# Scattering the weights of tile 1 in three parts (64, 32 and 32 tokens) in place of two halves

## The diff under test

Tile 1's tokens are split as 64, 32 and 32. In a part of 32, the 128 partitions hold 32 tokens four times, so that 32 picks of each copy are 32 dots. The middle part's weights are scattered as soon as its dots are done (8 quads, one-hots on ScalarE), and 8 quads remain after the last dot (one-hots on VectorE), with 4 diagonals in place of 8. The ring of the middle part has 6 slots, that of the last 5. The one-hots lie in another buffer.

```diff
-UT0, UT1, UT2, UP = 6, 7, 6, 3
+UT0, UT1, UT2, UT3, UP = 6, 7, 6, 5, 3
-ND, DG = 8, 2
+ND, DG = 4, 2
-HP = P // 2
-HQ = QUADS // 2
+PARTS = ((0, 64), (64, 32), (96, 32))
+NP = len(PARTS)
+LASTQ = PARTS[-1][0] // QT
...
-        U = [ring(0, UT0), ring(W_AT + P * P, 2) + [fifth] + ring(0, 4), [fifth] + ring(0, 4) + [xn1]]
+        U = [ring(0, UT0), ring(W_AT + P * P, 2) + [fifth] + ring(0, 4), [sixth, fifth] + ring(0, 4),
+             ring(0, 4) + [fifth]]
...
-                for hf in range(2):
-                    for pp, pc, op, oc in quadrants(hf):
+                for part in range(NP):
+                    for pp, pc, op, oc in blocks_of(part):
                         sp.dma_start(idx_p[pp, pc], idx1[op, oc]).then_inc(s["ld_idx"], 16)
...
 # scalar engine
-                gelu_half(L, 0)
-                turned_half(L, 0)
-                for q in range(HQ):
-                    one_hots(L, QUADS + q)
-                    if q:
-                        spread_out(L, 1, q - 1)
-                spread_out(L, 1, HQ - 1)
-                gelu_half(L, 1)
-                turned_half(L, 1)
-                for q in range(HQ):
-                    if q % (HQ // ND) == 0:
-                        diagonal(L, q // (HQ // ND))
-                    spread_out(L, 1, HQ + q)
+                for part in range(NP - 1):
+                    gelu_part(L, part)
+                    turned_part(L, part)
+                    first, w = PARTS[part]
+                    for q in range(first // QT, (first + w) // QT):
+                        one_hots(L, QUADS + q)
+                        if q * QT > first:
+                            spread_out(L, 1, q - 1)
+                    spread_out(L, 1, (first + w) // QT - 1)
+                gelu_part(L, NP - 1)
+                turned_part(L, NP - 1)
+                for q in range(LASTQ, QUADS):
+                    if q % 2 == 0:
+                        diagonal(L, (q - LASTQ) // 2)
+                    spread_out(L, 1, q)
...
 # vector engine
                         if j == PH + PH // 2 and k == 12:
-                            weigh_half(L, 0)
-                weigh_half(L, 1)
-                for q in range(HQ, QUADS):
+                            weigh_part(L, 0)
+                        if j == PH + 3 * PH // 4 and k == 8:
+                            weigh_part(L, 1)
+                weigh_part(L, NP - 1)
+                for q in range(LASTQ, QUADS):
                     one_hots(L, q)
...
 # tensor engine
-            def duplicate(L, hf):
+            def duplicate(L, part):
...
-                pe.wait_ge(s["dot_done"], L * NDOT + ND0 + hf * HP - (0 if hf else 3))
+                pe.wait_ge(s["dot_done"], L * NDOT + ND0 + PARTS[part][0] - (0 if part else 3))
                 for n in range(4):
-                    ins = mm(psum[n][:, :], sel[:, hf], xn1[:, n * BANK:(n + 1) * BANK], start=True, stop=True)
+                    ins = mm(psum[n][:, :], sel[:, part], xn1[:, n * BANK:(n + 1) * BANK], start=True, stop=True)
                 ins.then_inc(s["dup_ready"], 1)
...
                     if q == QUADS - 7:
                         duplicate(L, 1)
                     spread(L, 0, q)
-                turn_half(L, 0)
-                for q in range(HQ):
+                turn_part(L, 0)
+                for q in range(PARTS[1][0] // QT):
+                    if q == 12:
+                        duplicate(L, 2)
                     spread(L, 1, q)
-                turn_half(L, 1)
-                for q in range(HQ):
-                    spread(L, 1, HQ + q)
-                    if q % (HQ // ND) == HQ // ND - 1:
-                        diagonal(L, q // (HQ // ND))
+                turn_part(L, 1)
+                for q in range(PARTS[1][0] // QT, LASTQ):
+                    spread(L, 1, q)
+                turn_part(L, 2)
+                for q in range(LASTQ, QUADS):
+                    spread(L, 1, q)
+                    if q % 2:
+                        diagonal(L, (q - LASTQ) // 2)
```

More of the change, by code:

```diff
@@ L69 @@
 QUADS = P // QT
-HP = P // 2
-HQ = QUADS // 2
-NSEL = 2 * P + HP + 2
+PARTS = ((0, 64), (64, 32), (96, 32))
+NP = len(PARTS)
+LASTQ = PARTS[-1][0] // QT
+NSEL = NP * P + sum(w + P // w for _, w in PARTS[:2])
 W_AT, V_AT, VD_AT, T_AT = 8192, 0, 4096, 40960
@@ L144, in hybrid_encoder @@
         xn1 = carve(D)
-        oh1 = carve(2, QT, P)
-        oh2 = carve(2, QT, P)
+        sixth = carve(D)
         fifth = carve(D)
@@ L149, in hybrid_encoder @@
         gates_p = carve(P)
-        w_p = carve(2, P)
+        w_p = carve(NP, P)
         sel_all = carve(NSEL)
-        sel = sel_all[:, 0:2 * P].rearrange("p (a b) -> p a b", a=2)
-        gather_rows = sel_all[:, 2 * P:2 * P + HP]
-        of_half = sel_all[:, 2 * P + HP:NSEL]
+        sel = sel_all[:, 0:NP * P].rearrange("p (a b) -> p a b", a=NP)
+        fold, of_block, at_sel = {}, {}, NP * P
+        for _, wid in PARTS[:2]:
+            fold[wid] = sel_all[:, at_sel:at_sel + wid]
+            of_block[wid] = sel_all[:, at_sel + wid:at_sel + wid + P // wid]
+            at_sel += wid + P // wid
         def ring(at, n):
             return [arena[:, at + i * D:at + (i + 1) * D] for i in range(n)]
-        U = [ring(0, UT0), ring(W_AT + P * P, 2) + [fifth] + ring(0, 4), [fifth] + ring(0, 4) + [xn1]]
+        U = [ring(0, UT0), ring(W_AT + P * P, 2) + [fifth] + ring(0, 4), [sixth, fifth] + ring(0, 4),
+             ring(0, 4) + [fifth]]
         UX = ring(UT0 * D, 2) + [gB[:, :]]
@@ L190, in hybrid_encoder @@
         vdense = carver(VD_AT, W_AT)(DR, VD)
-        goh1 = gB[:, 0:2 * QT * P].rearrange("p (b i n) -> p b i n", b=2, i=QT)
-        goh2 = gB[:, 2 * QT * P:4 * QT * P].rearrange("p (b i n) -> p b i n", b=2, i=QT)
+        oh1 = gB[:, 0:2 * QT * P].rearrange("p (b i n) -> p b i n", b=2, i=QT)
+        oh2 = gB[:, 2 * QT * P:4 * QT * P].rearrange("p (b i n) -> p b i n", b=2, i=QT)
         poolw = carver(W_AT, ARENA)(4, 4, BANK)
@@ L266, in hybrid_encoder, with blocks_of, part_of, u_place @@
         u_got = [[ctx.enter_context(nc.semaphore(f"u{t}_got{i}")) for i in range(n)] for t, n in enumerate((UT0, UT1))]
-        u_got.append(u_got[1][2:] + [ctx.enter_context(nc.semaphore("u2_got"))])
+        u_got.append([ctx.enter_context(nc.semaphore("u2_got"))] + u_got[1][2:])
+        u_got.append(u_got[1][3:] + [u_got[1][2]])
         ux_got = [ctx.enter_context(nc.semaphore(f"ux_got{i}")) for i in range(UP)]
[L270 to L282, removed]
+        def blocks_of(part):
+            first, w = PARTS[part]
+            return [(slice(b * w, (b + 1) * w), slice(first, first + w),
+                     slice(first, first + w), slice(b * w, (b + 1) * w)) for b in range(P // w)]
+        N_BLOCKS = sum(P // w for _, w in PARTS)
+        def part_of(hk):
+            return max(i for i, (first, _) in enumerate(PARTS) if first <= hk)
+        def u_place(x, d):
+            return (0, d % UT0) if x == 0 else (1, d % UT1) if x == 1 else \
+                (2, 0) if x == 2 and d % UT2 == 0 else (1, (d % UT2 + 1) if x == 2 else 3 + d % UT3 if d % UT3 < 4 else 2)
+        def u_landed(L, x, d):
+            t0 = [u_place(0, i) for i in range(ND0)]
+            t1 = [u_place(i + 1, j) for i, (_, w) in enumerate(PARTS) for j in range(w)]
+            upto = d + 1 if x == 0 else ND0 + (PARTS[x - 1][0] if x else 0) + d + 1
+            order, place = t0 + t1, u_place(x, d)
+            return L * order.count(place) + order[:upto].count(place)
         def turn_bank(o, t, q):
@@ L299, in hybrid_encoder @@
         vd_got = [ctx.enter_context(nc.semaphore(f"vd_got{i}")) for i in range(DR)]
[L301 to L304, removed]
+        gathered = [(0, hk) for hk in range(LAST_T0)]
+        for i in range(HK - LAST_T0):
+            gathered += [(1, i), (0, LAST_T0 + i)]
+        gathered += [(1, hk) for hk in range(HK - LAST_T0, HK)]
         NV = len(gathered) - ND
@@ L427, in _, with unfold @@
                 sp.wait_ge(s["idx_ready"], ROUTES * (L + 1))
-                for hf in range(2):
-                    for pp, pc, op, oc in quadrants(hf):
+                for part in range(NP):
+                    for pp, pc, op, oc in blocks_of(part):
                         sp.dma_start(idx_p[pp, pc], idx1[op, oc]).then_inc(s["ld_idx"], 16)
                 sp.wait_ge(s["gates_ready"], L + 1)
-                for hf in range(2):
-                    for pp, pc, op, oc in quadrants(hf):
+                for part in range(NP):
+                    for pp, pc, op, oc in blocks_of(part):
                         sp.dma_start(gates_p[pp, pc], gates1[op, oc]).then_inc(s["ld_gates"], 16)
[L436 to L443, removed]
+                def unfold(part):
+                    sp.wait_ge(s["w_ready"], (NP + 1) * L + part + 2)
+                    for pp, pc, op, oc in blocks_of(part):
+                        sp.dma_start(wv[op, 1, oc], w_p[pp, part, oc]).then_inc(s["ld_wv"], 16)
+                for part in range(NP - 1):
```

(114 more changed lines are left out.)

## The computation

```python
def block(args):
    xt, e, g = args                       # 128 tokens, their 128 experts, their gates
    act = jax.nn.gelu(jnp.einsum('tkd,td->tk', u[e], xt), approximate=False)
    return jnp.einsum('tk,tkd->td', g * act, v[e])
```

## Baseline

| | us |
|---|---|
| time before, median of 3 runs (3006.53 to 3009.94) | 3009.53 |
| the profiled execution, its own time | 3007.43 |
| its span | 3005.6 |
| TensorE / VectorE busy | 2319.2 (77%) / 2130.7 (71%) |
| ScalarE / GpSimd busy | 824.9 (27%) / 1081.7 (36%) |
| chain of waits: DMA / TensorE / VectorE | 45% / 27% / 20% |
| a gather of `u`, issue to landing, median | 12.3 |
| a gather of `v`, issue to landing, median | 13.8 to 13.9 |

### Profiler output for the unedited kernel

How to read it: one execution, slowest core, us unless ns; L and a number is a source line. 1 busy time by engine, 2 the same in 40 slices (tenths; PEclk the granted TensorE clock), 3 DMA queues, 4 the chain that set the end, 5 groups by cost and what they waited for, 6 DMA issues and landing times.

```text
span 3005.6 us, 26389 instructions
## 1 busy us (share of the span) xinstructions
PE 2319.2 (77%) x9174; PEld 1707.0 (57%) x9174; DVE 2130.7 (71%) x3110; ACT 824.9 (27%) x2109; POOL 1081.7 (36%) x1028
## 2 busy tenths in 40 slices
PE   8999999778873332799999888788443419999996
PEld 4686545677862332566665557778432316666654
DVE  1242122799999989856666768989998997566667
ACT  1242120112228986100000021212298941000000
POOL 0000000523334333444456624323333334444665
PEclk8999999889985555899999998999755559999998
DMA  5333235899999999899999969999999998999999
GB/s 215 140 112 140 112 116 234 344 413 412 390 389 420 421 416 421 301 410 409 409 409 409 409 265 417 408 411 378 388 421 416 417 420 293 410 409 409 409 409 360
DMA packets 196883, 1058.78 MB, mean 352 GB/s; under 512 B 23952, under 2 KB 24592, under 8 KB 123664
## 3 DMA queue, kind: packets, MB, share of 16 engines
q0 software_dynamic: 147456, 805.37, 66.1%
q1 hardware_dynamic: 49296, 251.74, 21.2%
HBM read 1054.53 MB, written 2.10 MB: 352 GB/s over the span
## 4 chain that ended last, share of the span: by engine, by line
DMA 45%; PE 27%; DVE 20%; issue 3%; POOL 3%; ACT 2%; DVEq 0%; SPq 0%; ACTq 0%; POOLq 0%
DMA arena<-pvg,idx_all 20%; DMA arena<-pu,ints 14%; DVE arena L1311 10%; DMA xnT<-pvg,idx_all 7%; PE bank L1496 7%; DMA arena<-pu,idx_all 4%; PE bank L1581 3%; DVE h L1351 3%; PE bank L1784 3%; PE bank L1733 2%; PE low L1698 2%; PE bank L1791 1%; PE bank L1837 1%; PE low L1687 1%; POOL xnT L543 1%
## 5 line engine op out<-in xcount | busy, mean ns | idle before, releaser
L1311 DVE CUSTOM_DVE_ANT_0 arena<-arena,low 128x2048 f32<-128x2048 f32 x418 | 944.5, 2285 | 93.0 <-DMA arena<-pu,ints 39.9
L1858 PE MATMUL low<-arena 128*128 128x512 f32 x2048 | 901.7, 600 | 31.2 <-DMA arena<-pvd 30.6
L1858 PEld LDWEIGHTS low<-arena 128*128 128x128 f32 x2048 | 601.6, 296 | 331.1 <-DMA arena<-pvd 68.5
L527 POOL DMA_INDIRECT arena<-pu,idx_all x200 | 222.7, 1113 | 862.5 <-DVE idx_all L1280 567.1
L1351 DVE SCALAR_TENSOR_TENSOR h<-arena,cst,h 128x1024 f32<-128x1024 f32 x248 | 318.0, 1285 | 163.8 <-DMA arena<-pvg,idx_all 163.1
L1351 DVE SCALAR_TENSOR_TENSOR h<-xnT,cst,h 128x1024 f32<-128x1024 f32 x248 | 317.6, 1285 | 163.5 <-DMA xnT<-pvg,idx_all 162.3
L1837 PE MATMUL bank<-arena 128*128 128x128 f32 x768 | 194.9, 434 | 294.5 <-ACT arena L846 294.5
L543 POOL DMA_INDIRECT arena<-pvg,idx_all x256 | 280.6, 1096 | 242.9 <-DVE h L1351 177.6
L543 POOL DMA_INDIRECT xnT<-pvg,idx_all x256 | 280.5, 1096 | 238.6 <-DVE h L1351 178.0
L1837 PEld LDWEIGHTS bank<-arena 128*128 128x128 f32 x768 | 167.8, 322 | 322.4 <-ACT arena L846 321.4
L569 ACT ACTIVATE h<-low 128x512 f32<-128x512 f32 x8 | 4.3, 589 | 938.6 <-PE low L1858 938.6
(11 more groups left out here) (256 smaller groups left out, 2182.6 us busy)
## 6 DMA issues: line engine op xcount, KB each, us to landing
arena<-pvd SPq DMA_DIRECT2D x256, 512.0 KB, 6.8
arena<-w_proj SPq DMA_DIRECT2D x22, 2048.0 KB, 7.8
arena<-wq SPq DMA_DIRECT2D x16, 2048.0 KB, 11.9
arena<-w_out SPq DMA_DIRECT2D x9, 2048.0 KB, 7.7
gB<-gains SPq DMA_DIRECT2D x4, 1024.0 KB, 10.1
arena<-pu,ints POOLq DMA_INDIRECT x256, 12.3
xnT<-pvg,idx_all POOLq DMA_INDIRECT x256, 13.8
arena<-pvg,idx_all POOLq DMA_INDIRECT x256, 13.9
```

The costliest lines, as they stand in the source:

```text
L527: nc.gpsimd.indirect_dma_start(U[t][slot], None, pu[L], bass.IndirectOffsetOnAxis(idx_p[:, d:d + 1] if t else row(n), 0)).then_inc(u_got[t ...
L1311: vec.tensor_tensor_reduce(out=u, in0=u, in1=low[:, :] if staged else xns[0], scale=1.0, scalar=0.0, op0=ALU.mult, op1=ALU.add, accum_out= ...
L1858: ins = mm(psum[2 * t + c][:, 0:VH], W[t][:, :, n], vdense[:, n % DR, c * VH:(c + 1) * VH], start=False, stop=n == NK - 1)
```

## Timing with the edit

The edit cost 1.1% of the run time.

| | before | after |
|---|---|---|
| time, median (lowest to highest) | 3008.68 (3006.53 to 3009.94) | 3041.45 (3037.4 to 3044.38) |
| profiled execution: its time / span | 3007.43 / 3005.6 | 3044.38 / 3042.6 |
| ScalarE busy | 824.9 | 896.2 |
| VectorE busy | 2130.7 | 2114.9 |

The ratio is 1.0112, 95% interval 1.0099 to 1.0125: the changed kernel is 1.1% slower. The profiled execution is the slowest of its four, so the traces differ by 37.0 us and the medians by 32.8.

What follows compares the result with a forecast made beforehand. It took the DMA engines to bound tile 1's last 64 dots and the hand-over to v. Per layer 19 to 21 us lost, 9.4 gained, 1 for index pieces: 11 slower, 22 in all, 3032 us, 8 in 10 between 3016 and 3045.

Steps and rivals of the forecast that it cites:

- Direction and time: Whole kernel: slower, at 3032 us; chance of slower 0.87, of faster 0.07, of within 0.2% 0.06.
- Four fewer diagonals and eight fewer quads, 14.5 us off each layer: Hand-over from last dot to first addition of v: four of eight steps go, 3.6 x 4 = 14.5 us off.
- Four more gathered rows in the DMA-bound phase, 5 us back: After the hand-over: four more rows of 0.52 MB remain, at 421 GB/s giving back 5 us per layer.
- VectorE stands from 1141 to 1166 us: After dot 96: VectorE waits until about 1166 us for the third duplicate, issued before quad 12 of the first half's scatter.
- The duplicate was priced at 6.9 us: Third duplicate on TensorE: eight passes of 512 columns take about 6.9 us at a granted clock of 0.50.
- dot 96 was put at 1141 us: Tile 1's dots: at 2.46 us a dot from the weighing at 1094.02 us, dot 96 ends at 1141 us.
- Loss of 17 to 21 us (19 to 21 in the sum) by that wait: VectorE's wait after dot 96: DMA idles once the slots' work is done and restarts late, losing this per layer.
- five full gathers, 12.5 us of DMA work: During VectorE's wait: five slots hold 5 x 2.49 = 12.5 us of DMA work before DMA idles.
- The 4 us at the restart: After VectorE's wait: DMA waits about 4 us more for a slot to be used and reissued.
- Six more index pieces, 1 us a layer: Index transfers: six further pieces cost 1 us per layer.
- The way to the other side, 2991 us if the duplicate did not hold up the dots: At the third duplicate: slots and catching up absorb the wait, leaving only 9.4 us gained per layer; faster had chance 0.07.
- near 1228 us: ScalarE's scatter of the first quarter, eight quads of 5.17 us, ends then, ahead of the late last dot.

## Afterwards

### Why the prediction was right, and which of its terms were off

**The main cause.** The tokens' third duplicate stands in TensorE's program behind twelve quads of the first 64 tokens, which ScalarE cannot deliver before it is needed. The weights of these tokens are ready after dot 77, near 1097 us. Dot 96 ends 46 us later, at 1142.9 us. But a quad takes ScalarE 5.17 us, with ScalarE busy 9.9 us of every 10, so twelve take 62 us, and all 16 go on to about 1184 us. So VectorE stood 25.06 us at dot 97 (26.18 in layer 1), the DMA engines ran out of gathers for 20 us, and the stretch from dot 96 to the last dot took 22.4 and 24.9 us more.

That ScalarE's lateness is what costs, and not this one place, the runs show. With the duplicate before quad 8, VectorE stood 6.54 us at dot 97 and 15.17 us for the middle part's gelu (3030.04 us). With the middle part's weighing nine dots later as well, it stood 9.65 us for the last gelu (3017.85 us), of which 6.9 us come from that new place, by ScalarE's idle time of 8.38 us in place of 1.50. With ScalarE's squares and clamps of tile 1 left out and all else as changed, the time was 3004.84 us, ratio 0.9996 to the kernel before; as changed it is 1.0112. How much of the loss better places alone would take off, with ScalarE's work as it is, stays open. By estimate, 3017.85 us less those 6.9 us (7.2 in layer 1), it is all of it: about 3004 us, level with the kernel before.

TensorE did not pass the blocked quad to get at the duplicate. The Trainium skill says the same in "TensorE: Matmul & The Clock Gate", Step-by-step: what each phase is for: matmuls stay in program order and only weight loads are pulled ahead. The trace agrees: the duplicate starts at 1162.86 us, 20 us after its data was ready and as quad 11 ends.

**Direction and time: right.** 3032 us in a range of 3016 to 3045 was forecast; 3041.45 was measured. The forecast took 22 us of loss, and the medians differ by 32.8: the wait and the index pieces were both taken too small, and the width of the range covered it.

**Four fewer diagonals and eight fewer quads, 14.5 us off each layer: right.** The stretch from the last dot to the first addition of v fell by 13.3 and 15.1 us.

**Four more gathered rows in the DMA-bound phase, 5 us back: right.** From the first to the last addition of v it takes 5.6 and 5.5 us longer.

**VectorE stands from 1141 to 1166 us: right.** It stood from 1142.9 to 1168.0. The length came out by two errors that cancel. The duplicate was priced at 6.9 us and took 4.97 us, 1.9 us less. And dot 96 was put at 1141 us, from a mean of 2.46 us a dot, where the kernel before already ended it at 1139.36:

```profile
1137.07 2.29 DVE L1311 CUSTOM_DVE_ANT_0 arena<-arena,low 128x2048 f32<-128x2048 f32 x1 [0.20 <-DMA arena<-pu,ints]
```

Both ends of the wait then came 3.6 us later than in the kernel before, dot 96 and quad 11 alike.

**Loss of 17 to 21 us (19 to 21 in the sum) by that wait: too small, the mis-sized term.** It was 22.4 and 24.9 us. The forecast's own working gives 25 - 12.5 + 4 = 16.5 us; for the 19 to 21 of its sum it shows none. It took five full gathers, 12.5 us of DMA work, as still ahead when VectorE stops. But the DMA engines work on those gathers while the last dots run: after dot 96 they were empty by about 1151.3 us, 8.4 us later. The 4 us at the restart were right: dot 97 starts at 1167.98 us, and the DMA engines move again from about 1172.3. That makes 25.1 - 8.4 + 4.3 = 21.0 us without work. With the slow start they moved 9.4 MB less than at 421 GB/s, 22.4 us of work; in layer 1 it is 22.8 us of the 24.9, and the rest is open. In the kernel before, with nothing changed but its own duplicate put late, 23.1 us more of such waiting cost 22.6 us in a layer.

**Six more index pieces, 1 us a layer: too small.** The stretch up to dot 96 grew by 3.6 us in each layer. GpSimd waited 7.36 us for the pieces in place of 1.36, and the DMA engines moved 1.1 MB less in the 10 us around it, 2.6 us at 421 GB/s. The rest of the 3.6 us was not isolated; the pieces of the gates became ten as well, which the forecast did not count.

**The way to the other side, 2991 us if the duplicate did not hold up the dots: wrong.** With the duplicate moved four quads earlier the wait at dot 97 was 6.54 us, and the time 3030.04 us. The step that failed is the one on ScalarE: its end "near 1228 us" was called early enough because it was held against the late last dot, and not against the 1220 us that it had to meet for the gain to come. It also left out that VectorE's program would stop at the weighing after dot 105. Even without ScalarE's backlog, with the squares and clamps of tile 1 left out, the gain did not come: the third duplicate costs a wait of 6.2 us, and the stretch from dot 96 to the last dot is 3.3 and 4.5 us longer; up to dot 96 it is 3.4 and 4.4 us, counted from the first dot of tile 1; and the four more gathered rows cost 5.5. Together they use up the 13 to 14 us of the shorter hand-over. How the 3.3 and 4.5 us divide between that wait and the ring of five slots was not isolated.

### What to carry to other kernels

Before work is moved under another stretch, add up what the engine that gets it already has there: here it had 39 us of idle time at the end of the stretch, the new work was 41 us and could start only after its old work, at 1184 us, and the sum decided, not the idle time. Add up as well what must pass through the engine before the point where another one reads it: here 12 quads of 5.17 us after 1097 us, against a dot due at 1143. When a wait is taken away by moving one instruction, look whether it comes back at the next place where the same late engine is read, and whether the late engine now stands for an answer of yours, as it did for 8.38 us here. And where the DMA engines were the bound, a consumer's pause of 25.06 us, longer than the work in flight, cost 22.4 us, since the ring's slots counted only for what was left in them when the pause began (8.4 us of a full 12.5), and the restart took 4.3 us back.

### What the runs showed of the hardware

- The granted clock was 0.50 (1.2 GHz) while TensorE waited for quads, busy 4.15 us of 10, and rose to 1.00 (2.4 GHz) while the duplicate of dot 97 ran, which followed a quad without a gap; its eight passes of 512 columns took 4.97 us. The duplicate of dot 65 came after an idle time of 12.40 us, had 0.50 for the first 4 us, and took 6.06 us.
- Ten small index transfers in place of four made the gather behind them wait 7.36 us in place of 1.36, about 1 us for each further piece.
- A ScalarE quad is 15 instructions in 5.17 us, of which eight squares of 128 columns take 2.34 us; VectorE forms the same one-hots in 1.8 us (0.69 for one and 1.11 for four instructions). The Trainium skill's "ScalarE: Activation LUTs", Rules for kernel authors, gives about 0.3 us an instruction plus 0.83 ns an element: by an estimate from these, 0.41 us for each square. In the trace a square lasts 0.39 us, and as successive ones overlap, one starts each 0.29 us.
